# Two u units in groups of steps beside the gates, six more early ring slots, and the late slots joined in another order, in an eight-core decoder layer

## The chip, the cores and the metric

One Trainium2 chip. The program runs on all 8 cores at once, without collectives; each core reads its inputs from HBM and writes its own share of the outputs. The time is the device time of the slowest core, in microseconds (us). A measurement of this kernel can tell about 2% from no change.

## What is computed

One layer of a hybrid decoder for 512 prompt tokens and 8 sample tokens, in float32, model width 1024. Cut to what matters:

```python
h = rmsnorm(x, g_mix)
proj = h @ w_in + b_in      # q, k, v, o (1024 each), ig, fg (4 each), u (512), gate logits (2 x 1024)
# branch A: chunkwise mLSTM, 4 heads of 256, from q, k, v, ig, log_sigmoid(fg)
yA = (sigmoid(o) * headnorm(hA) * g_hn) @ w_a
# branch B: S5, 32 groups of 16 channels, 64 complex states each, a scan over the tokens
yS = gelu(Re(C s) + D * u);  yB = (yS * sigmoid(yS @ w_glu + b_glu)) @ w_b
x = x + (sigmoid(gA) * yA + sigmoid(gB) * yB) @ w_out
hf = rmsnorm(x, g_ffn)
x = x + (silu(hf @ w_ff1) * (hf @ w_ff3)) @ w_ff2       # 2816 hidden columns
y = rmsnorm(x, g_final)     # and the new states of both branches
```

## The kernel before, in words

**Tiling.** A core holds x transposed for all 520 tokens (features on partitions, 8 tiles of 128 features) and makes the dense outputs for its own 64 prompt tokens and one sample token, T = 65 rows. Every weight is therefore streamed through every core: 140 units of 128 x 1024 float32 (524 kB), numbered n = 0 to 139 in the order of use (`HOME` gives their place in HBM). The order is: two units of u (U0, U1; `AT_U`), eight of q (Q0 to Q7), two of u (U2, U3), eight of k transposed (KT, from n = 12 = `N_KT`), eight each of o (from 20 = `N_O`), gate B (28), v (36), gate A (44), w_a (52 = `N_A`), two of GLU (60), four of w_b (62), eight of w_out (66 = `N_OUT`), and 66 of the FFN (from 74 = `N_FF`).

**Precision in parts.** For 110 of the 140 units (`SPLIT`) ScalarE writes a rounded copy of the unit (w_high, `ahead` in its block, line 604), VectorE the rest (w_low, `ahead` in its block, line 926, over the unit itself), and TensorE adds three fast products in place of one slow one (`product`, line 1346; six matmuls of 512 columns for a dense unit). The other 30 are used whole (line 1344). There are three high buffers, and a fourth from KT5 on, free at `smalls_done`. Both engines work strictly down their written programs, so where a call of `ahead(k)` stands decides what a unit's preparation waits behind.

**The ring.** Units land in slots, tiles of 4 kB per partition. `ring()` (line 154) makes the table ahead of time: a queue of slots, each taken from the front and put back at the end; `JOINS` adds slots to the front when unit n is reached, since their memory is first used by other tiles. Six slots are there from the start; slot 6 joins at O6, slot 7 at GB7, slots 8 to 10 at A0, 11 to 17 at B1, 18 to 20 at FF6 and 21 to 26 at FF14. The sync engine issues all loads in order (`load(n)`, line 514): a reused slot waits until its previous unit is used up (`unit_used`), a new one for the end of the tile beneath it. So OUT0, in slot 14 over the C blocks, waits for `y_done`, the S5 output matmuls, and every later load stands behind it.

**The start.** x arrives in five DMAs (one feature tile, one, then three of two tiles, 512 kB each); U0 is issued after the second, U1 after the fifth. VectorE multiplies x by the gain (x_gained, line 943) and adds up the squares that ScalarE makes (line 615), tile by tile. TensorE does for each k the step k of the gate logits (lines 1434, 1435) and the step k - 1 of U0 (`u_step`, lines 1414, 1415), then U1 with the two matmuls of the squares (lines 1387, 1388, `ms_done`) after its first step, then the dense product of q. Behind `ms_done` ScalarE takes the roots (lines 625, 626) and VectorE runs a long list: reciprocals, own rows, gates, `take_u(0)`, w_low of Q1, `take_u(1)`, w_low of Q3, forget gates, B of the S5 branch, w_low of Q7.

**The middle.** After KT come the turned products of q (`take_gs`, `turn_g`, `take_g`), the block table of the S5 branch (line 1500), 32 matmuls that make the S5 inputs (line 1515), and then two things side by side: GpSimd's scan (`s5_scan`, lines 474 to 509), and TensorE's scores, o, gate B, v, gate A and w_a. They meet in `s5_outputs` (line 1629), after unit A5. GLU, w_b, w_out and the FFN follow.

Of the kernel before, what the change touches and what calls it, by code (L numbers as in the profile page):

```python
# [28 lines left out]
KC = D // P  # L29
# [24 lines left out]
N_KT = N_Q + KC  # L54
# [101 lines left out]
def ring():  # L156

    queue, slots, nth, before, last = [], [], [], [], {}
    for n in range(N_UNITS):
        for first, joining in JOINS:  # L160
            if n == first:
                queue = list(joining) + queue
        s = queue.pop(0)
        queue.append(s)
        slots.append(s)
        before.append(last.get(s))
        nth.append(slots.count(s))
        last[s] = n
    return slots, nth, before


SLOT, NTH, BEFORE = ring()


# [37 lines left out]
def build(nc, wst, xt, xtok, col_p, row_p, b_v, bias_gates, g_fin, wg, wk_part, wv_part, bz, cz, c_own, c_part, x_own,  # L212
          y_o, cp_o, cs_o, ns_o, m_o, s5_o):
    ctx = ExitStack()
    with ctx:
# [40 lines left out]

        RH, RL = (sb(n, [P, KC, T], dt=F32R) for n in ("rows_high", "rows_low"))
        at = cursor[0]
# [108 lines left out]
        XR, = over(at, cursor[0] - at, [("x_features", [P, KC, SLOTS])])  # L367
        XT, = over(at, cursor[0] - at, [("x_tokens", [P, SC, D])])
# [144 lines left out]
        def _(sp):  # L513
            def load(n):
                if BEFORE[n] is not None:
                    sp.wait_ge(unit_used, BEFORE[n] + 1)
                elif SLOT[n] == AFTER_STATES:
                    sp.wait_ge(xs_done, PAIRS)
                elif SLOT[n] == AFTER_MIXED:
                    sp.wait_ge(z_done, 4)  # L520
                elif SLOT[n] == AFTER_KEYS:
                    sp.wait_ge(k_done, 1)
                elif SLOT[n] == AFTER_OWN:
                    sp.wait_ge(unit_used, N_GA + KC)
# [10 lines left out]
                sp.dma_start(W[SLOT[n]][:], wst[HOME[n]]).then_inc(w_in[SLOT[n]], 16)  # L535
# [9 lines left out]
            load(AT_U[1])  # L545
# [5 lines left out]
            for n in range(AT_Q + 4, N_KT + 2):  # L551
# [3 lines left out]
            for n in range(N_KT + 2, N_O + RING):  # L555
                load(n)
# [18 lines left out]
            for n in range(N_A + 3, N_A + 14):  # L575
                load(n)
# [3 lines left out]
            for n in range(N_A + 14, N_UNITS):  # L580
                load(n)
# [7 lines left out]
        def _(act):  # L589
# [4 lines left out]
            def ahead(k):  # L594

                while split[0] < len(SPLIT) and SPLIT[split[0]] < k:
                    i = split[0]
                    n = SPLIT[i]
                    act.wait_ge(w_in[SLOT[n]], 16 * NTH[n])
# [312 lines left out]
        def _(dve):  # L912
# [413 lines left out]
        def _(pe):  # L1326
# [3 lines left out]
            def unit():  # L1330
# [7 lines left out]
                pe.wait_ge(w_in[SLOT[n]], 16 * NTH[n])  # L1338
# [73 lines left out]

            def u_step(c, k, w):
# [5 lines left out]
            def project_u(c):  # L1419
                w = unit()  # L1420
                if c >= 2:
                    pe.wait_ge(u_ready, c - 1)
                for k in range(KC):
                    if (c, k) == (1, 1):
                        squares()
# [4 lines left out]
            for k in range(KC):  # L1430
                pe.wait_ge(xg_ready, k + 1)
                for half in range(2):
                    tokens = slice(HALF * half, HALF * half + HALF)
                    mm(ps[64 * half:64 * half + 32, 2, 0:HALF], WG[:, k, 0:32], XG[:, k, tokens], start=k == 0, stop=k == KC - 1)
                    last = mm(ps[64 * half + 32:64 * half + 36, 2, 0:HALF], WG[:, k, 32:36], XG[:, k, tokens], start=k == 0, stop=k == KC - 1)
                if k == KC - 1:
                    last.then_inc(gates_done, 1)
                keep_clock(7, {0: 3, 1: 3}.get(k, 0))
                if k == 1:
                    w_first = unit()  # L1440
# [452 lines left out]
```

## Time and profile before

| | us |
|---|---|
| device time, median of 3 runs | 363.75 (362.98 to 387.81) |
| profiled execution, its own device time | 366.75 |
| span of its slowest core (core 7), first to last instruction | 365.0 |
| spans of the other seven cores | 357.8 to 363.9 |
| TensorE, matmuls, busy | 341.8 (94%) |
| VectorE busy | 262.3 (72%) |
| ScalarE busy | 200.9 (55%) |
| GpSimd busy | 138.0 (38%) |

The profile is of one execution. The span leaves 1.75 us of its device time outside, ahead of the first and behind the last instruction. Rows name the source line (L1346), the engine (PE TensorE, DVE VectorE, ACT ScalarE, POOL GpSimd, SPq the sync engine's queue) and the tiles. A square bracket at the end of a timeline row tells how long the engine was idle before it, and what ended that.

### The profile page before, as it was taken

The numbers are of one execution on the slowest core, as the hardware profiler recorded it, in microseconds if no ns is written. First come the engines' busy times: TensorE is split into PE (matmuls) and PEld (weight loads), VectorE is DVE, ScalarE is ACT, GpSimd is POOL, SyncE is SP. The second block draws the span as 40 slices with busy tenths as digits, with TensorE's granted clock in tenths as the row PEclk, the third lists the DMA queues.
The fourth block names the chain that finished last, engine by engine and source line by source line (L and its number), as shares of the span: only waits on it lengthen the run. The fifth ranks groups of instructions, "written<-read, shape, count | busy, mean of one in ns | idle before, by whom it ended". The sixth has DMA issues, their size and how long they took to land.

```text
span 365.0 us, 4730 instructions; the slowest of 8 cores (357.8 to 365.0 us)
## 1 busy us (share of the span) xinstructions
PE 341.8 (94%) x1743; PEld 219.4 (60%) x1743; DVE 262.3 (72%) x354; ACT 200.9 (55%) x287; POOL 138.0 (38%) x188
## 2 busy tenths in 40 slices
PE   8799899987999999999999996999999999999993
PEld 6366358744788668655555844754555555555662
DVE  2519998856855978442774992488778989887893
ACT  2426594556747145231492552407499777767683
POOL 2267501000019999999998995001000000000001
PEclk9899899998999999999999998998999999999998
DMA  6982494086409399399999521999999999999941
GB/s 178 306 267 81 121 308 150 0 266 190 121 2 294 138 303 328 92 319 314 316 319 332 217 58 47 314 276 284 350 329 319 325 345 351 313 320 309 340 175 31
DMA packets 23187, 86.21 MB, mean 236 GB/s; under 512 B 2688, under 2 KB 2944, under 8 KB 22524
## 3 DMA queue, kind: packets, MB, share of 16 engines
q1 hardware_dynamic: 22654, 84.46, 72.0%
q0 software_dynamic: 288, 1.22, 0.8%
q8 instruction: 14, 0.23, 0.2%
q10 hardware_dynamic: 222, 0.23, 0.2%
q14 instruction: 9, 0.07, 0.1%
HBM read 84.41 MB, written 1.48 MB: 235 GB/s over the span
## 4 chain that ended last, share of the span: by engine, by line
PE 40%; POOL 30%; DVE 7%; DMA 7%; ACT 3%; issue 2%; POOLq 0%; ACTq 0%; DVEq 0%
PE ps L1346 25%; POOL s_states L478 7%; POOL tree_product L474 7%; DMA w<-wst 7%; POOL tree_product L477 6%; POOL tree_cross L476 4%; POOL tree_cross L475 4%; PE ps L1344 3%; PE ps L1515 2%; PE ps L1414 2%; DVE w_low L926 2%; PE ps L1415 2%; ACT w_high L604 1%; PE ps L1500 1%; PE ps L1669 1%
## 5 line engine op out<-in xcount | busy, mean ns | idle before, releaser
L926 DVE TENSOR_TENSOR w_low<-w,w_high 128x1024 fp32r<-128x1024 f32 x110 | 150.0, 1391 | 35.4 <-ACT w_high L604 34.4
L604 ACT CAST w_high<-w 128x1024 fp32r<-128x1024 f32 x110 | 112.9, 1047 | 59.9 <-PE ps L1346 34.4
L1346 PE MATMUL ps<-w_high,rows_high 128*65 128x512 f32 (+1 forms) x130 | 53.4, 411 | 2.9 <-DVE w_low L926 2.8
L1346 PE MATMUL ps<-w_low,rows_high 128*65 128x512 f32 (+1 forms) x130 | 50.1, 386 | 0.0
L1346 PE MATMUL ps<-w_high,rows_low 128*65 128x512 f32 (+1 forms) x130 | 49.9, 384 | 0.0
L474 POOL TENSOR_TENSOR tree_product<-s_states,abar_powers 128x896 f32<-128x896 f32 (+11 forms) x16 | 22.9, 1429 | 52.9 <-ACT s_states L711 51.7
L909 POOL TENSOR_TENSOR x_normed<-x,g_final 65x256 f32<-65x256 f32 x2 | 1.4, 716 | 106.0 <-DVE x L1314 106.0
L1346 PEld LDWEIGHTS ps<-w_high,rows_high 128*65 128x65 f32 x130 | 18.1, 139 | 17.5 <-issue 6.5
L478 POOL TENSOR_TENSOR s_states<-s_states,tree_product 128x896 f32<-128x896 f32 (+11 forms) x16 | 26.5, 1654 | 1.3
L1346 PEld LDWEIGHTS ps<-w_low,rows_high 128*65 128x65 f32 x130 | 18.1, 139 | 11.4 <-issue 2.5
L1346 PEld LDWEIGHTS ps<-w_high,rows_low 128*65 128x65 f32 x130 | 18.0, 138 | 11.3 <-issue 0.8
L477 POOL TENSOR_TENSOR tree_product<-tree_product,tree_cross 128x896 f32<-128x896 f32 (+11 forms) x20 | 23.5, 1174 | 1.6
L1346 PE MATMUL ps<-w_high,h_own_high 128*65 128x512 f32 x46 | 20.6, 449 | 2.6 <-DVE w_low L926 2.6
L1414 PE MATMUL ps<-x_gained,w 128*128 128x257 f32 x64 | 21.0, 410 | 0.5 <-DMA w<-wst 0.5
L1415 PE MATMUL ps<-x_gained,w 128*128 128x256 f32 x64 | 19.8, 391 | 0.0
L1346 PE MATMUL ps<-w_high,hidden_high 128*65 128x512 f32 (+1 forms) x46 | 17.9, 389 | 1.6 <-DVE w_low L926 1.4
L640 ACT COPY u_by_step<-u_before 32x224 f32<-32x224 f32 x28 | 16.5, 590 | 4.7 <-DVE u_own L973 4.0
L1346 PE MATMUL ps<-w_low,h_own_high 128*65 128x512 f32 x46 | 18.6, 404 | 0.0
L1346 PE MATMUL ps<-w_high,h_own_low 128*65 128x512 f32 x46 | 18.6, 404 | 0.0
L1346 PE MATMUL ps<-w_low,hidden_high 128*65 128x512 f32 (+1 forms) x46 | 17.6, 383 | 0.0
L1346 PE MATMUL ps<-w_high,hidden_low 128*65 128x512 f32 (+1 forms) x46 | 17.6, 383 | 0.0
L1344 PE MATMUL ps<-w,h_own 128*65 128x512 f32 x36 | 17.2, 610 | 0.0
(360 smaller groups left out, 602.2 us busy)
## 6 DMA issues: line engine op xcount, KB each, us to landing
w<-wst SPq DMA_DIRECT2D x140, 512.0 KB, 15.0
x_tokens<-xtok SPq DMA_DIRECT2D x1, 2048.0 KB
x_features<-xt SPq DMA_DIRECT2D x3, 512.0 KB, 11.8
c_own_sample<-c_own SPq DMA_DIRECT2D x1, 1024.0 KB, 9.2
v_part_weights<-wv_part SPq DMA_DIRECT2D x1, 1024.0 KB, 12.1
c_part_samples<-c_part SPq DMA_DIRECT2D x1, 1024.0 KB, 11.4
out_cs<-c_part_samples POOLq DMA_DIRECT2D x1, 1024.0 KB, 9.7
q_absorbed_tokens<-bias_gates SPq DMA_DIRECT2D x2, 260.0 KB
```

The lines of the kernel that those rows point to most:

```text
L474: own.add(tt(prod, frm, a_re, ALU.mult))
L475: own.add(tt(cross[:, 0], frm[:, 1], a_ni, ALU.mult))
L476: own.do(tt(cross[:, 1], frm[:, 0], a_im, ALU.mult))
L477: own.do(tt(prod, prod, cross, ALU.add))
L478: own.do(tt(to, to, prod, ALU.add))
L604: act.copy(WH[HIGH_IN[i]][:], W[SLOT[n]][:]).then_inc(hi_ready, 1)
L640: return act.copy(by_pair[32 * j:32 * j + 32, q, cs, 0:NB], uP[32 * q:32 * q + 32, cs, j:PAST:STEP])
L926: return tt(to, whole, high.bitcast(F32), ALU.subtract)
L1344: return mm(out, rows[2], w[:, cols], start=start, stop=stop)
L1346: last = mm(out, rows[r], w[part][:, cols], start=start and t == 0, stop=stop and t == 2)
L1414: mm(ps[:, 4 + c % 2, 0:U_HALF], w[:, P * k:P * k + P], XG[:, k, 0:U_HALF], start=k == 0, stop=k == KC - 1)
L1415: last = mm(ps[:, 6 + c % 2, 0:PAST + T - U_HALF], w[:, P * k:P * k + P], XG[:, k, U_HALF:PAST + T], start=k == 0, stop=k == KC - 1)
```

## The change

It touches six places and no arithmetic.

1. U1 is issued directly behind U0, so ahead of the last three x DMAs.
2. TensorE takes gates, U0 and U1 in groups of steps: steps 0 and 1 of the gates, then of U0, then of U1; steps 2 and 3 likewise; then steps 4 to 7 of the gates, the two matmuls of the squares, and steps 4 to 7 of U0 and U1.
3. Six slots are added for a time: 27 (over rows_high and rows_low) for Q4; 28 to 31 (over x_features) for Q5, Q6, Q7, U2 and then KT5 to KT7; and slot 20, which was a late one, also from O0 to GA7 (over the B blocks). `LAST_USE` takes them out of the queue in time. Q4 has no wait, Q5 waits until all x is multiplied and squared, O0 for `rows_raw`; U3 to KT4 then take slots 0 to 5.
4. Because early and late slots over the same place share a semaphore, the load counts go by `ARRIVAL`.
5. The late slots join in another order. OUT0 to OUT5 now go into slots 5, 8, 9, 10, 6, 7 (free after A0 to A5), and only OUT6 takes slot 14 with its wait for `y_done`. V0 takes slot 7 in place of GB7, O7 slot 6 in place of O6, A0 a ring slot and A1 slot 8. The wait for `at_done` and the loads of x_own and g_final stand behind OUT5.
6. Preparation is called elsewhere: VectorE makes w_low of Q1 ahead of `take_u(0)`; ScalarE makes w_high of KT6 right after the first `take_gs` and w_high of KT7 after the second, and VectorE makes w_low of KT6 after its second `take_gs`.

```diff
-JOINS = ((0, range(RING)), (N_O + RING, range(AFTER_STATES, AFTER_MIXED)), (N_GB + 7, range(AFTER_MIXED, AFTER_VALUES)),
-         (N_A, range(AFTER_VALUES, AFTER_OWN)), (N_A + 11, range(AFTER_OWN, AFTER_MEMORY)),
-         (N_FF + 6, range(AFTER_MEMORY, AFTER_MERGE)), (N_FF + 14, range(AFTER_MERGE, SLOTS_END)))
+ON_ROWS, ON_X, ON_B, EARLY_END = SLOTS_END, SLOTS_END + 1, AFTER_MEMORY + 2, SLOTS_END + 5
+JOINS = ((0, range(RING)), (AT_Q + 4, range(ON_ROWS, ON_X)), (AT_Q + 5, range(ON_X, EARLY_END)), (N_O, (ON_B,)),
+         (N_O + 7, (AFTER_STATES,)), (N_V, (AFTER_MIXED,)), (N_A + 1, range(AFTER_VALUES, AFTER_OWN)),
+         (N_B, (AFTER_OWN,)), (N_B + 2, (AFTER_KEYS,)), (N_B + 3, (AFTER_HEADS,)), (N_OUT + 6, range(AFTER_S5, AFTER_MEMORY)),
+         (N_FF + 6, range(AFTER_MEMORY, AFTER_MERGE)), (N_FF + 13, range(AFTER_MERGE, SLOTS_END)))
+LAST_USE = {ON_ROWS: AT_Q + KC - 1, ON_B: N_GA + KC - 1, **{s: N_KT + KC - 1 for s in range(ON_X, EARLY_END)}}
...
         s = queue.pop(0)
+        while n > until.get(s, N_UNITS):
+            del until[s], last[s]
+            s = queue.pop(0)
...
                 if BEFORE[n] is not None:
                     sp.wait_ge(unit_used, BEFORE[n] + 1)
+                elif SLOT[n] == ON_X:
+                    sp.wait_ge(xg_ready, KC)
+                    sp.wait_ge(sq_ready, KC)
+                elif n == N_O:
+                    sp.wait_ge(rows_raw, 1)
...
                 if i == 1:
                     load(AT_U[0])
-            load(AT_U[1])
+                    load(AT_U[1])
...
-            for n in range(N_A + 3, N_A + 14):
+            for n in range(N_A + 3, N_OUT + 6):
                 load(n)
             sp.wait_ge(at_done, 2)
...
             ahead(N_KT + 6)
             take_gs(0)
+            ahead(N_KT + 7)
             act.wait_ge(u_ready, 4)
             stack(1, 0)
             for h in range(H):
                 if h + 1 < H:
                     take_gs(h + 1)
+                if h == 0:
+                    ahead(N_KT + KC)
...
+            ahead(AT_Q + 2)
             take_u(0)
-            ahead(AT_Q + 2)
             take_u(1)
...
                 if h == 0:
+                    ahead(N_KT + 7)
                     take_smalls()
...
-            for k in range(KC):
-                pe.wait_ge(xg_ready, k + 1)
...
-                if k:
-                    u_step(0, k - 1, w_first)
-            u_step(0, KC - 1, w_first)
-            project_u(1)
+            w_first = []
+            for ks in ((0, 1), (2, 3), (4, 5, 6, 7)):
+                for k in ks:
+                    gates_step(k)
+                    if k < 2:
+                        keep_clock(3, 3)
+                if ks[-1] == KC - 1:
+                    squares()
+                for c in range(2):
+                    if ks[0] == 0:
+                        w_first.append(unit())
+                    for k in ks:
+                        u_step(c, k, w_first[c])
```

## Rows read from the trace of the kernel before

**Rows 1.** The page's slices: 40 equal parts of the span, DMA tenths and GB/s

```profile
DMA  6982494086409399399999521999999999999941
GB/s 178 306 267 81 121 308 150 0 266 190 121 2 294 138 303 328 92 319 314 316 319 332 217 58 47 314 276 284 350 329 319 325 345 351 313 320 309 340 175 31
```

**Rows 2.** The chain that ended last, in order of time: start us, us, what

```profile
296.08 16.64 PE ps L1346 x72
...
327.28 19.44 DMA w<-wst
```

**Rows 3.** Windows: busy us of each engine, TensorE clock, DMA share, GB/s

```profile
9.50:17.70 8.20, 5.94 (x28) 2.88 (x28) 4.70 (x9) 3.84 (x8) 2.11 (x10) 0.79 0.98 304
209.50:224.50 15.00, 11.64 (x100) 6.45 (x99) 9.75 (x7) 4.98 (x7) 13.86 (x9) 0.93 0.14 39
299.80:326.80 27.00, 27.00 (x121) 15.94 (x120) 24.44 (x23) 20.31 (x22) 0.00 (x0) 1.00 1.00 327
327.30:346.70 19.40, 18.41 (x94) 11.00 (x93) 15.01 (x14) 13.03 (x14) 0.00 (x0) 1.00 1.01 328
```

**Rows 4.** ScalarE's groups, 326 to 350 us: count, busy, mean ns, idle before

```profile
L604 ACT CAST w_high<-w 128x1024 fp32r<-128x1024 f32 x15 | 15.8, 1050 | 7.7 <-DMA w<-wst 7.5 <-PE ps L1346 0.2
```

**Rows 5.** Timeline of the sync engine's queue, 198 to 240 us: start us, us, what

```profile
208.90 0.33 SPq L578 DMA_DIRECT2D x_own<-x_own  x1
...
224.46 17.07 SPq L535 DMA_DIRECT2D w<-wst  x17
```

**Rows 6.** Timeline of TensorE, 0 to 60 us, with its idle time in brackets

```profile
9.56 0.70 PE L1414 MATMUL ps<-x_gained,w 128*128 128x257 f32 x2 [0.49 <-DMA w<-wst]
...
12.90 0.41 PE L1434 MATMUL ps<-x_gained,gate_weights 128*32 128x260 f32 x1 [2.20 <-DVE x_gained L943]
...
13.47 0.70 PE L1414 MATMUL ps<-x_gained,w 128*128 128x257 f32 x2
...
26.10 0.96 PE L1388 MATMUL ps<-s_states,ones 128*128 128x448 f32 x2
26.90 0.60 PE L1414 MATMUL ps<-x_gained,w 128*128 128x257 f32 x2
...
27.77 0.59 PE L1414 MATMUL ps<-x_gained,w 128*128 128x257 f32 x2
...
37.96 0.62 PE L1346 MATMUL ps<-w_high,h_own_high 128*65 128x512 f32 x1 [1.99 <-DVE w_low L926]
...
50.07 0.44 PE L1346 MATMUL ps<-w_high,h_own_high 128*65 128x512 f32 x1 [0.65 <-DVE w_low L926]
```

**Rows 7.** Timeline of VectorE, 0 to 52 us

```profile
18.94 0.70 DVE L949 TENSOR_TENSOR s_states<-s_states 128x520 f32<-128x520 f32 x1
...
48.79 1.23 DVE L926 TENSOR_TENSOR w_low<-w,w_high 128x1024 fp32r<-128x1024 f32 x1
```

**Rows 8.** Timeline of TensorE, 77 to 98 us and 218 to 225 us

```profile
79.49 0.71 PE L1366 MATMUL ps<-column_params,q_absorbed_tokens 65*128 65x65 f32 x8 [1.52 <-DVE q_absorbed_tokens L1003]
...
86.05 0.66 PE L1346 MATMUL ps<-w_high,rows_high 128*65 128x512 f32 x1 [2.25 <-DVE w_low L926]
...
90.81 3.82 PE L1500 MATMUL ps<-column_params,bbar_powers 128*128 128x128 f32 x32
...
222.39 1.99 PE L1629 MATMUL ps<-s_states,c_blocks 128*32 128x65 f32 x64 [3.36 <-POOL s_final L509]
```

**Rows 9.** Timeline of ScalarE, 68 to 92 us

```profile
68.84 3.82 ACT L677 COPY bbar_powers<-bbar_compact 64x2048 f32<-64x2048 f32 x2 [3.86 <-DVE bbar_compact L985]
76.53 1.05 ACT L604 CAST w_high<-w 128x1024 fp32r<-128x1024 f32 x1 [3.87 <-DMA w<-wst]
```

**Rows 10.** Timeline of GpSimd, 107 to 224 us: the scan

```profile
108.41 1.72 POOL L474 TENSOR_TENSOR tree_product<-s_states,abar_powers 128x896 f32<-128x896 f32 x1 [51.69 <-ACT s_states L711]
...
188.53 0.53 POOL L478 TENSOR_TENSOR s_states<-s_states,tree_product 128x128 f32<-128x128 f32 x1
...
190.43 2.42 POOL L478 TENSOR_TENSOR s_states<-s_states,tree_product 128x64 f32<-128x64 f32 x1
```

More of the change, by code:

```diff
@@ L75, with arrival @@
     6, 7, 8, 11, 12, 13, 14, 18, 21, 27)
-JOINS = ((0, range(RING)), (N_O + RING, range(AFTER_STATES, AFTER_MIXED)), (N_GB + 7, range(AFTER_MIXED, AFTER_VALUES)),
-         (N_A, range(AFTER_VALUES, AFTER_OWN)), (N_A + 11, range(AFTER_OWN, AFTER_MEMORY)),
-         (N_FF + 6, range(AFTER_MEMORY, AFTER_MERGE)), (N_FF + 14, range(AFTER_MERGE, SLOTS_END)))
+ON_ROWS, ON_X, ON_B, EARLY_END = SLOTS_END, SLOTS_END + 1, AFTER_MEMORY + 2, SLOTS_END + 5
[4 more added lines that the diff above has]
+LAST_USE = {ON_ROWS: AT_Q + KC - 1, ON_B: N_GA + KC - 1, **{s: N_KT + KC - 1 for s in range(ON_X, EARLY_END)}}
+def arrival(s):
+    return s if s < SLOTS_END else s - SLOTS_END + AFTER_MERGE
 (H_OWN_PARTS, QUERIES_PARTS, HEADS_PARTS, S5_OUT_PARTS, S5_GLU_PARTS, MIX_PARTS, FFN_IN_PARTS) = range(1, 8)
@@ L156, in ring @@
 def ring():
-    queue, slots, nth, before, last = [], [], [], [], {}
+    queue, slots, nth, before, last, until = [], [], [], [], {}, dict(LAST_USE)
     for n in range(N_UNITS):
@@ L161, in ring @@
             if n == first:
+                assert not set(joining) & set(queue)
                 queue = list(joining) + queue
         s = queue.pop(0)
+        while n > until.get(s, N_UNITS):
+            del until[s], last[s]
+            s = queue.pop(0)
         queue.append(s)
@@ L166, in ring @@
         before.append(last.get(s))
-        nth.append(slots.count(s))
+        nth.append(sum(arrival(o) == arrival(s) for o in slots))
         last[s] = n
@@ L172 @@
 SLOT, NTH, BEFORE = ring()
+ARRIVAL = [arrival(s) for s in SLOT]
 def places(sizes):
@@ L255, in build @@
         slots_over(at, cursor[0] - at, AFTER_OWN, 1)
+        at = cursor[0]
         RH, RL = (sb(n, [P, KC, T], dt=F32R) for n in ("rows_high", "rows_low"))
+        slots_over(at, cursor[0] - at, ON_ROWS, 1)
         at = cursor[0]
@@ L367, in build @@
         XR, = over(at, cursor[0] - at, [("x_features", [P, KC, SLOTS])])
+        slots_over(at, cursor[0] - at, ON_X, EARLY_END - ON_X)
         XT, = over(at, cursor[0] - at, [("x_tokens", [P, SC, D])])
@@ L534, in load @@
                     sp.wait_ge(mixt_done, 2)
-                sp.dma_start(W[SLOT[n]][:], wst[HOME[n]]).then_inc(w_in[SLOT[n]], 16)
+                sp.dma_start(W[SLOT[n]][:], wst[HOME[n]]).then_inc(w_in[ARRIVAL[n]], 16)
             x_flat = [v.rearrange("p k n -> p (k n)") for v in (XR[:], xt)]
@@ L550, in _ @@
             sp.dma_start(BZ[:].rearrange("p c q n -> p (c q n)"), bz).then_inc(bz_in, 16)
-            for n in range(AT_Q + 4, N_KT + 2):
+            for n in range(AT_Q + 4, N_KT + 4):
                 load(n)
@@ L554, in _ @@
             sp.dma_start(BR[1:2, :], b_v).then_inc(cz_in, 16)
-            for n in range(N_KT + 2, N_O + RING):
+            for n in range(N_KT + 4, N_O + RING):
                 load(n)
@@ L579, in _ @@
             sp.dma_start(gf[:], g_fin).then_inc(xo_in, 16)
-            for n in range(N_A + 14, N_UNITS):
+            for n in range(N_OUT + 6, N_UNITS):
                 load(n)
@@ L598, in ahead @@
                     n = SPLIT[i]
-                    act.wait_ge(w_in[SLOT[n]], 16 * NTH[n])
+                    act.wait_ge(w_in[ARRIVAL[n]], 16 * NTH[n])
                     if HIGH_BEFORE[i] is not None:
@@ L1337, in unit @@
                     return WH[HIGH_IN[i]], WL[SLOT[n]]
-                pe.wait_ge(w_in[SLOT[n]], 16 * NTH[n])
+                pe.wait_ge(w_in[ARRIVAL[n]], 16 * NTH[n])
                 return W[SLOT[n]]
@@ L1411, in small_step, with gates_step @@
                         last.then_inc(smalls_done, 1)
+            def gates_step(k):
+                pe.wait_ge(xg_ready, k + 1)
+                for half in range(2):
+                    tokens = slice(HALF * half, HALF * half + HALF)
+                    mm(ps[64 * half:64 * half + 32, 2, 0:HALF], WG[:, k, 0:32], XG[:, k, tokens], start=k == 0, stop=k == KC - 1)
+                    last = mm(ps[64 * half + 32:64 * half + 36, 2, 0:HALF], WG[:, k, 32:36], XG[:, k, tokens], start=k == 0, stop=k == KC - 1)
+                if k == KC - 1:
+                    last.then_inc(gates_done, 1)
             def u_step(c, k, w):
@@ L1420, in project_u @@
                 w = unit()
-                if c >= 2:
-                    pe.wait_ge(u_ready, c - 1)
+                pe.wait_ge(u_ready, c - 1)
                 for k in range(KC):
-                    if (c, k) == (1, 1):
-                        squares()
                     if c == 3:
@@ L1428, in project_u @@
                     u_step(c, k, w)
-            for k in range(KC):
-                pe.wait_ge(xg_ready, k + 1)
[L1432 to L1440, printed above, removed]
-                if k:
-                    u_step(0, k - 1, w_first)
-            u_step(0, KC - 1, w_first)
-            project_u(1)
+            w_first = []
[11 more added lines that the diff above has]
+                        u_step(c, k, w_first[c])
             pe.wait_ge(rb_ready, 1)
```

## The prediction

> **What bounds the kernel now.** I read the slices first, to see where the loads stand still [rows 1]. The DMA engines are nearly full in the last third (slices 26 to 38) and have holes ahead of it: near nothing in slices 8 and 12, and little in slices 23 to 25. So no single engine bounds the whole, and each stage has to be asked for itself. The chain of waits says what ends last [rows 2]: from 327 us to 347 us it is "DMA w", and before that TensorE. The windows confirm the tail [rows 3]. From 299.8 to 326.8 TensorE is busy 27.0 of 27.0 us and the DMA share is 1.00; from 327.3 to 346.7 the DMA share is still full, but TensorE has 18.4 us of 19.4. In that stretch ScalarE's 15 copies stand idle 7.5 us for the landing of their unit [rows 4]. The FFN thus begins with units in stock and uses it up by about 325 us. A unit takes TensorE 16.64 / 12 = 1.387 us [rows 2], while at 327 GB/s it lands every 524 kB / 327 = 1.60 us [rows 3].
>
> Why is there no more stock? From 209.5 to 224.5 us the DMA share is 0.14 [rows 3]. The sync engine issues x_own at 208.90 and nothing of w until 224.46 [rows 5], just behind the S5 outputs, which began at 222.39 after 3.36 us of waiting for GpSimd's scan [rows 8]: OUT0 wants the slot that they free.
>
> Before 108 us another thing bounds. The scan starts at 108.41, when the last S5 input is copied [rows 10], and runs to 222; TensorE works on from the same inputs to 219.0 [rows 8]. So what comes earlier at 108 comes earlier throughout. Up to there TensorE stands idle 2.20, 1.99, 0.65 [rows 6], 1.52 and 2.25 us [rows 8].
>
> **The start (changes 1, 2, 6).** U1 lands ahead of the last three x parts. At 304 GB/s [rows 3] its 524 kB cost them 1.7 us, so gate step 2 moves from 12.90 [rows 6] to 14.6. U0 landed by 9.56 [rows 6], so U1 is there at about 11.3, and TensorE does four u steps in the wait for x, where it did one. A gate step takes 13.47 - 12.90 = 0.57 us, a u step 27.77 - 26.90 = 0.87 [rows 6]. From 14.6 it does gate steps 2 and 3 (1.1), four u steps (3.5), gate steps 4 to 7 (2.3) and the squares' matmuls (1.0): 22.5 us. x and squares allow this: the last sum of squares ends at 19.6 [rows 7], so at 21.3 with the delay. Before, the squares' matmuls ended at 26.10 + 0.96 = 27.06 [rows 6]. That is 4.5 us earlier at full clock. But the granted clock over 9.5 to 17.7 us was 0.79, a mix of its two levels, 1.2 and 2.4 GHz, after idle time [rows 3, 6]. The lower one cost 0.21 x 8.2 = 1.7 us there; my 22.5 has it nowhere, and after the change TensorE still has idle time ahead of x's third part. With it 2.8 us are left, and I take 2.5. The eight u steps that are now behind the squares (6.9 us) are no loss: the roots, reciprocals and gates of VectorE run beside them, and U1 ends at about 32.
>
> VectorE then decides. Behind the roots it works without a gap until w_low of Q7 at 48.79 + 1.23 = 50.02 [rows 7], and TensorE waits for it. That list has the same members in another order, so it ends 2.5 us earlier. The wait of 1.99 us at Q1 goes, as Q1's w_low no longer stands behind `take_u(0)` and TensorE comes with more work in hand; but what TensorE gains there it loses again ahead of Q7, where it now waits longer than 0.65 us. Early landing of Q4 to Q7 is worth nothing by itself here, for the same reason. Term: 2.5 us. Bounds: 4.5 (no half clock, nothing late); -1 if two more half-clock stretches follow from the longer waits.
>
> **KT and the turned q (changes 3, 6).** KT5's slot was U3's, so it lands when ScalarE has long been idle: 3.87 us until 76.53 [rows 9]. Behind that one copy stand w_low, the copy that the first turn waits for (1.52 us), and w_high of KT6 and KT7 behind eight small copies, for which TensorE waits 2.25 us [rows 8]. After, KT5 to KT7 lie in slots 28 to 30, whose units (Q5 to Q7) are used up by 52 us. ScalarE is free at 68.84 + 3.82 = 72.7 [rows 9] and a copy takes it 1.05 [rows 4], a w_low 1.23 [rows 7]. In the clock of before, KT5 is copied by 73.7 and split by 75.1 (VectorE has `take_u(3)` first); KT6 is copied after the first `take_gs` and split by 79.9, KT7 behind four more small copies by 83.7. TensorE wants them at about 80.3, 82.2 and 83.6, so no wait is left. Besides, the matmul after the wait of 2.25 took 0.66 us, the same one at 50.07 only 0.44 [rows 6, 8]: a stretch at the lower level, worth some 1.5 us. So the table's matmuls, at 90.81 before [rows 8], begin 1.52 + 2.25 + 1.5 = 5.3 us earlier. ScalarE then comes 0.7 us late with the first table copy, since its small copies no longer fall in idle time: term 4.6 us. Bounds: 2.0 (only the second wait goes) and 5.3.
>
> **The middle (changes 3, 5).** O1 to O5 load earlier, V0 to GA7 one unit earlier; TensorE had no wait there, so nothing at either end: 0, bounds -1 and 1. x_own and g_final are issued about 10 us later than 208.90, and are wanted by the residual sum behind w_out, some 40 us after that: 0.
>
> **The tail (change 5).** OUT0 to OUT5 follow A0 to A5, which TensorE ends one by one up to 219.0 [rows 8], at 1.4 to 1.9 us each, so they are issued from about 210.6 on and six units land in the hole: 6 x 1.60 = 9.6 us of stock more when OUT6 starts as OUT0 did. Before, 20 of the 66 FFN units were left to TensorE at 327 us (19.44 / 1.60 = 12 steps in the chain's piece and the eight behind it), each short of 1.60 - 1.387 = 0.21 us: 4.3 us. 9.6 covers it. What is late next is TensorE itself at 1.387 us a unit, with VectorE (24.4 of 27.0 us busy [rows 3]) close behind. The turns of the last hidden columns keep a little of it: term 4.0 us. Bounds: 0, and 4.6.
>
> **Sum.** 2.5 + 4.6 + 0 + 4.0 = 11.1 us. In the profiled execution: 366.75 - 11.1 = 355.65, with a span of 353.9. The median of the runs stood 3.0 below that execution; against it the time is 363.75 - 11.1 = 352.65, so 352.7 us, or 3.1% less. The kernel's other cores are at most 7 us shorter and have the same waits, so another may become the slowest but not by much.
>
> **Rivals.**
> *The start gives nothing.* U1 ahead of x starves TensorE for 1.7 us more, and longer idle times bring more time at the lower clock. For it: 0.79 in the first stage [rows 3]. Against: VectorE's list hangs on the squares alone, and half of the eight u steps ahead of them are now done in time that was idle. Time 352.7 + 2.5 = 355.2.
> *The tail stays.* VectorE's w_low becomes the pace: at 1.23 us [rows 7] plus the hidden layer's share it has 2.6 us to spare in 27 [rows 3]. Or the six units land late, when their DMAs run slower than 1.60 us each. Time 352.7 + 4.0 = 356.7; with the first rival too, 359.2.
> *More than that.* The stretches at the lower clock vanish in the slowest core, and it loses a further 3 to 4 us: 349.
> *Slower.* The scan of GpSimd stretches. It is 114 us long [rows 8, 10], and its members' times depend on VectorE: a sum of 64 elements a partition took 2.42 us at 190.43, one of 128 elements 0.53 at 188.53 [rows 10]. Each such blockage costs 1.9 us. Six more in a scan eat the 11.1 us; ten give 371.7. It decides once the scan is longer than 125 us. Against: VectorE has the same operations beside the scan as before, only some 10 us earlier together with it. The Trainium skill (SBUF — State Buffer, Who interferes with whom) says that a VectorE instruction with two SBUF inputs contends with a GpSimd instruction that reads SBUF, and that the second one waits out the first. By that rule w_low, with two inputs, is the blocker, and the number of w_low beside the scan is what to count; the change adds none, so the rule would leave the sum as it is, unless their places fall worse.
> *It does not do what it says.* If OUT0 to OUT5 still stood behind another wait, this is the second rival.
>
> **How the numbers follow.** The forecast 0.51 (350.5 to 355), start lost 0.16, tail lost 0.12, both 0.07, more than the sum 0.10, the slower one 0.04. The likeliest gives 352.7. The range goes from the deeper case to between the last two losses: 349 to 358. About 2% (below 356.5, above 371.0) can be told from no change: faster 0.80, same 0.17, slower 0.03.
>
> **What would show it.** Squares' matmuls ended near 24.5 us; no wait of TensorE at Q1, and a longer one at Q7; no wait for KT5 to KT7; the scan starting near 101 us and 114 us long; the DMA share well above 0.14 ahead of the S5 outputs; in the last 30 us ScalarE's copies waiting for TensorE, not for a landing. Wrong it is if the scan starts after 104 us, if it grows, or if the copies still wait for landings.

## The result, and the profile after

The changed kernel takes 382.1 us (median of 4 runs, 381.61 to 383.17), the kernel before 364.11 (4 runs, 362.98 to 387.81) on the same chip. The ratio is 1.0526, 95% interval 1.0472 to 1.0581: slower by 5%. The forecast was 352.7, in a range of 349 to 358.

One thing has to be said to read any number below: in some executions of the kernel before (that of 387.81 us by its time, as its clocks are not on record), and in all executions of the change here, one or more pairs of cores show a granted TensorE clock of 0.81 of full speed over a long stretch, and I call such a pair slowed and an execution without one undisturbed.

The profile after, each core: span and mean granted clock.

```profile
core 0: 380.5 us, clock 0.902
core 1: 378.7 us, clock 0.897
core 2: 380.6 us, clock 0.897
core 3: 378.0 us, clock 0.900
core 4: 356.6 us, clock 0.972
core 5: 359.7 us, clock 0.970
core 6: 359.7 us, clock 0.970
core 7: 357.0 us, clock 0.979
```

Two kinds of core run the same program. Cores 4 to 7 end at 357 to 360 us, where the eight cores of before took 357.8 to 365.0; cores 0 to 3 are some 20 us longer. Span times mean clock is a rough estimate of the span at full speed: 380.5 x 0.902 = 343 us for core 0, 359.7 x 0.970 = 349 for core 5. By it the slowed core loses 37 us to its clock against core 5's 11, and has 6 us less of everything else, since a slower TensorE waits less for the others: its S5 outputs, at 242.96, followed without idle time. The windows of the profile after show where it loses them, core 0 first, then core 5 (columns as in [rows 3]).

```profile
57.00:67.00 10.00, 10.00 (x49) 7.46 (x49) 8.15 (x16) 3.46 (x4) 0.00 (x0) 0.81 0.03 14
80.00:190.00 110.00, 108.08 (x463) 76.24 (x462) 65.34 (x92) 46.77 (x84) 74.56 (x73) 0.81 0.55 181
204.00:217.00 13.00, 12.69 (x45) 6.89 (x44) 12.60 (x12) 8.94 (x16) 12.77 (x6) 0.81 0.98 319
220.00:240.00 20.00, 19.56 (x186) 14.02 (x184) 11.65 (x22) 9.01 (x16) 0.00 (x0) 1.00 0.30 102
...
57.00:67.00 10.00, 10.00 (x57) 7.64 (x55) 8.45 (x14) 3.46 (x4) 0.00 (x0) 1.00 0.02 7
80.00:190.00 110.00, 108.90 (x533) 75.51 (x531) 72.05 (x91) 52.15 (x93) 83.83 (x84) 1.00 0.72 232
```

Both are busy throughout, and core 0 issues 463 matmuls where core 5 issues 533. The clock is 0.81, between its two usual levels of 1.2 and 2.4 GHz, in the three windows shown between 57 and 217 us (from 70 to 75 and from 198 to 201 us it is even 0.50), and 1.00 over 220 to 240 us with TensorE as busy. TensorE's timeline of core 0 shows the fall itself, in the middle of U2, a run of 128x128 matmuls that had begun at 50.24:

```profile
55.88 0.59 PE L1449 MATMUL ps<-x_gained,w 128*128 128x257 f32 x2
56.31 0.66 PE L1450 MATMUL ps<-x_gained,w 128*128 128x256 f32 x2
56.80 0.70 PE L1449 MATMUL ps<-x_gained,w 128*128 128x257 f32 x2
```

TensorE does not wait there; the same pair of matmuls takes 0.70 us for 0.59.

The undisturbed core 5 shows what the rest of the change did. First its start: VectorE, GpSimd and TensorE.

```profile
38.15 1.21 DVE L1065 TENSOR_TENSOR_SCAN cum_f<-ones,log_f_valid 4x512 f32<-4x512 f32 x1
42.90 0.69 DVE L1070 TENSOR_TENSOR bbar_compact<-b_blocks 128x512 f32<-128x512 f32 x1 [3.54 <-POOL s_setup L909]
...
45.74 1.23 DVE L951 TENSOR_TENSOR w_low<-w,w_high 128x1024 fp32r<-128x1024 f32 x1
...
38.22 1.52 POOL L897 TENSOR_SCALAR minus_im_powers<-abar_powers 128x144 f32<-128x144 f32 x1
...
42.55 0.26 POOL L909 TENSOR_SCALAR s_setup<-s_setup 128x16 f32<-128x16 f32 x1
...
20.49 0.96 PE L1414 MATMUL ps<-s_states,ones 128*128 128x448 f32 x2
...
35.29 0.44 PE L1372 MATMUL ps<-w_high,h_own_high 128*65 128x512 f32 x1 [0.96 <-DVE w_low L951]
...
47.02 0.69 PE L1372 MATMUL ps<-w_high,h_own_high 128*65 128x512 f32 x1 [4.98 <-DVE w_low L951]
```

The squares' matmuls end at 21.45 (L1388 ended at 27.06, [rows 6]), but VectorE then stands idle 3.54 us for the constants that GpSimd prepares for the S5 branch (s_setup), and TensorE 4.98 us at Q7. At Q3 TensorE waits 0.96 us for w_low, where it had no wait on core 7 before. In the kernel before, no core's VectorE waited for s_setup for more than 0.04 us: GpSimd had its list ready at 38.34, with the same operation at 0.58 us where it is 1.52 above (timeline of GpSimd, kernel before):

```profile
32.71 0.58 POOL L872 TENSOR_SCALAR minus_im_powers<-abar_powers 128x144 f32<-128x144 f32 x1
...
38.08 0.26 POOL L884 TENSOR_SCALAR s_setup<-s_setup 128x16 f32<-128x16 f32 x1
```

Then, still core 5 after: ScalarE's copy of KT5, the scan's first operation, TensorE at the S5 outputs and behind them, the sync engine's queue, and ScalarE between 320 and 344 us.

```profile
71.20 1.04 ACT L626 CAST w_high<-w 128x1024 fp32r<-128x1024 f32 x1
...
102.28 1.73 POOL L491 TENSOR_TENSOR tree_product<-s_states,abar_powers 128x896 f32<-128x896 f32 x1 [53.95 <-ACT s_states L736]
...
216.25 1.99 PE L1659 MATMUL ps<-s_states,c_blocks 128*32 128x65 f32 x64 [3.36 <-POOL s_final L526]
...
204.47 8.78 SPq L557 DMA_DIRECT2D w<-wst  x6
...
218.32 27.87 SPq L557 DMA_DIRECT2D w<-wst  x17
...
L626 ACT CAST w_high<-w 128x1024 fp32r<-128x1024 f32 x18 | 18.8, 1051 | 4.1 <-PE ps L1372 3.8
```

And its windows around the S5 outputs, over 209.5 to 224.5 (as in [rows 3]) and 215 to 229 us:

```profile
209.50:224.50 15.00, 11.64 (x90) 6.48 (x89) 5.45 (x7) 4.31 (x6) 7.88 (x5) 0.69 0.94 283
215.00:229.00 14.00, 12.76 (x85) 6.60 (x86) 4.44 (x9) 2.82 (x4) 2.46 (x4) 0.51 0.91 285
```

KT5 is copied with no wait for its landing (3.87 us in [rows 9]). The scan starts at 102.28 for 108.41 and is 113.9 us long (102.28 to 216.20), so it did not stretch. Six loads of w_out go out at 204.47, and the hole in the DMA share is filled, 0.94 for 0.14. Late in the FFN ScalarE waits 3.8 us for TensorE and no longer for landings (7.5 us in [rows 4]). Against that, TensorE waits 3.36 us for the scan and is then at the lower level, 0.51, over 215 to 229. The kernel before had 1.00 on its core 5 in the same window, behind a wait of 0.86:

```profile
215.00:229.00 14.00, 13.14 (x115) 8.20 (x115) 8.56 (x12) 5.52 (x10) 3.82 (x4) 1.00 0.61 191
```

### The profile page after: what moved, and what is told of

The parts are those of the page before. It is cut to its first block, busy times and chain, and to the rows that moved or that the text cites. A ratio compares the mean times of both kernels' runs of the same rounds, so it can differ in the third digit from the quotient of the medians.

```text
span 380.6 us, 4731 instructions; the slowest of 8 cores (356.6 to 380.6 us)
## 1 busy us (share of the span) xinstructions
PE 362.4 (95%) x1743; PEld 234.9 (62%) x1743; DVE 257.2 (68%) x354; ACT 201.4 (53%) x287; POOL 134.4 (35%) x188
## 4 chain that ended last, share of the span: by engine, by line
PE 79%; DVE 6%; POOL 5%; DMA 3%; ACT 3%; issue 1%; SPq 1%; ACTq 0%; DVEq 0%; POOLq 0%
PE ps L1372 36%; PE ps L1370 7%; DVE w_low L951 5%; PE ps L1599 4%; PE ps L1555 4%; PE ps L1580 4%; PE ps L1545 3%; DMA x_features<-xt 3%; PE ps L1449 3%; POOL s_setup L858 2%; PE ps L1450 2%; PE ps L1625 2%; PE ps L1649 2%; PE ps L1392 1%; ACT w_high L626 1%
## 5 line engine op out<-in xcount | busy, mean ns | idle before, releaser
L951 DVE TENSOR_TENSOR w_low<-w,w_high 128x1024 fp32r<-128x1024 f32 x110 | 147.7, 1372 | 38.4 <-ACT w_high L626 36.3
L491 POOL TENSOR_TENSOR tree_product<-s_states,abar_powers 128x896 f32<-128x896 f32 (+11 forms) x16 | 21.6, 1351 | 64.4 <-ACT s_states L736 63.2
L1372 PE MATMUL ps<-w_high,h_own_high 128*65 128x512 f32 x46 | 23.1, 502 | 8.0 <-DVE w_low L951 8.0
L495 POOL TENSOR_TENSOR s_states<-s_states,tree_product 128x896 f32<-128x896 f32 (+11 forms) x16 | 24.3, 1517 | 1.3
L1449 PE MATMUL ps<-x_gained,w 128*128 128x257 f32 x64 | 22.3, 433 | 1.1 <-DMA w<-wst 1.1
L1450 PE MATMUL ps<-x_gained,w 128*128 128x256 f32 x64 | 21.3, 416 | 0.0
L1372 PE MATMUL ps<-w_low,h_own_high 128*65 128x512 f32 x46 | 20.3, 440 | 0.0
L1372 PE MATMUL ps<-w_high,h_own_low 128*65 128x512 f32 x46 | 20.1, 438 | 0.0
L1370 PE MATMUL ps<-w,h_own 128*65 128x512 f32 x36 | 19.4, 675 | 0.0
L1372 PEld LDWEIGHTS ps<-w_high,h_own_high 128*65 128x65 f32 x46 | 7.1, 154 | 17.7 <-DVE w_low L951 12.1
```

Source lines behind the costliest of these rows:

```text
L491: own.add(tt(prod, frm, a_re, ALU.mult))
L495: own.do(tt(to, to, prod, ALU.add))
L951: return tt(to, whole, high.bitcast(F32), ALU.subtract)
L1370: return mm(out, rows[2], w[:, cols], start=start, stop=stop)
L1372: last = mm(out, rows[r], w[part][:, cols], start=start and t == 0, stop=stop and t == 2)
L1449: mm(ps[:, 4 + c % 2, 0:U_HALF], w[:, P * k:P * k + P], XG[:, k, 0:U_HALF], start=k == 0, stop=k == KC - 1)
```

## The experiments

How often a pair is slowed differs from chip to chip, so each number stands beside the kernel before on its own chip. "Slowed" counts executions with at least one core below a mean clock of 0.93; the two cores of a pair (0-1, 2-3, 4-5, 6-7) always went together (189 pairs in 109 of 216 executions). Ratios are over undisturbed executions, against the kernel before, and leave out those over 1.5% above the fastest of their kernel: two of e1's four, one of e8's six, one of g4's seven. With them the ratios are 0.994, 0.996 and 0.993.

| chip | kernel | slowed | ratio (95%) |
|---|---|---|---|
| B | before | 2 of 13 | |
| B | e1_q7_early | 0 of 4 | 0.9859 (0.9756 to 0.9962) |
| B | e2_before_q7_late | 1 of 4 | 1.0203 (1.0133 to 1.0273) |
| B | e3_start_undone | 0 of 4 | 0.9853 (0.9804 to 0.9901) |
| B | e4_start_only | 5 of 11 | 0.9984 (0.9952 to 1.0017) |
| C | before | 18 of 31 | |
| C | r1 and r2, the change | 14 of 14 | none undisturbed |
| C | e7_q7_filled | 4 of 4 | none undisturbed |
| C | f1, as e1 | 5 of 6 | one, 361.58 us |
| C | f4, as e4 | 4 of 4 | none undisturbed |
| C | e6_out_behind_y | 5 of 10 | 0.9950 (0.9923 to 0.9976) |
| C | e8_scan_wait_filled | 5 of 11 | 0.9942 (0.9881 to 1.0002) |
| C | e9_groups_undone | 4 of 7 | 0.9950 (0.9844 to 1.0055) |
| D | before | 3 of 24 | |
| D | g1_late_all | 7 of 7 | none undisturbed |
| D | g2_late_odd | 2 of 8 | 0.9895 (0.9849 to 0.9941) |
| D | g3, as e3 | 2 of 11 | 0.9926 (0.9888 to 0.9965) |
| D | g4_start_undone_late_odd | 4 of 11 | 0.9914 (0.9874 to 0.9954) |
| E | before | 4 of 11 | |
| E | h1_late_by_pairs | 8 of 8 | none undisturbed |
| E | h2_late_even | 7 of 8 | one, 360.81 us |

**Is it the idle time ahead of Q7?** e1 calls w_low of Q7 ahead of the wait for GpSimd's constants, in the change; e2 puts it later in the kernel before.

```diff
+            ahead(AT_Q + KC)
             dve.wait_ge(s5_pool, 3)
...
-            ahead(AT_Q + KC)
             own.add(tt(av[:]
```

> The changed kernel, with VectorE's w_low of Q7 made ahead of its wait for GpSimd's S5 setup (it stood 3.5 us in that wait, and TensorE 5.0 us idle until 47.0 us). Theory A (that idle time, with the lower clock after it and the full load that all cores take up together at 51 us, is what brings the granted clock of 0.81 that four cores of the changed kernel show from 56 to 218 us): the 0.81 is gone in most runs, every core between 350 and 358 us, device time 355 to 360 us. Theory B (the 0.81 comes from the denser work of the start as such: gates, U0 and U1 without a pause in all cores): 0.81 from about 50 us in every run, device time 377 to 384 us, at most 4 us below the changed kernel.

> The kernel before, with one thing moved: VectorE's w_low of Q7 stands behind the two maxima of the gate rows, some 5 us later, so that TensorE idles about 5.5 us at about 50 us. Nothing else of the change. Theory A: the granted clock of 0.81 comes in most runs, device time 380 us and over. Theory B: no 0.81 beyond the kernel before's own share of runs; the time is that of before plus 4 to 6 us (the idle time and one stretch at the lower level), 367 to 371 us.

Neither slowed a pair often: 0 of 4 and 1 of 4. e2 costs 2%, 372.5 to 375.3 us where I had expected at most 371, so time at Q7 is on the path. e1's four executions took 359.1 to 366.8 us, 0.6% below before on average, which can't be told from nothing. On chip B this looked like the cause removed.

**Which part carries it?** e3 is the change with the whole start of before, e4 the kernel before with the changed start.

> The changed kernel with the start of before: U1 issued behind x, gates and U0 step by step, squares behind U1's first step, w_low of Q1 behind take_u(0). The slots, the joins and the later preparation stay as changed. Both theories A and B: TensorE waits under 1.5 us for Q7, and no 0.81 in most runs; device time 353 to 358 us. A third theory C (the 0.81 comes from the early landing of units or from the KT stage without its two waits, so from the part that this kernel keeps): 0.81 in most runs and over 375 us.

> The kernel before with only the start changed: U1 behind U0, the groups of steps, w_low of Q1 ahead of take_u(0). Slots and joins as before, so Q4 to Q7 land as their slots come free. Theories A and B: 0.81 in most runs and a device time of 383 to 390 us, since VectorE again waits for GpSimd's setup and TensorE 4 to 5 us for Q7. Theory C: no 0.81, and the time within 3 us of the kernel before.

The start alone changes the undisturbed time by nothing, 0.9984, so its term is 0.6 us with an interval of 1.8 to -0.6; and it brings the slowed pairs, 5 of 11 against 2 of 13. That share is neither the "most runs" nor the "no 0.81" that I had expected. All else in the change, without the start (e3), is 1.5% below before: 360.0 to 362.7 us, above my 353 to 358. Over all five versions chip B does not tell the new start from the old: 5 of 15 executions slowed (e1, e4) against 3 of 21 (before, e2, e3).

**The same on chip C, which slows pairs more often.** r1 is the change; e7 fills the wait for Q7 with 20 matmuls on ones; f1 repeats e1 and f4 repeats e4.

```diff
+            def fill(k):
+                if k == KC - 2:
+                    pe.wait_ge(u_ready, 2)
+                    keep_clock(7, 20)
-            dense((0, 1), own_h, parts=H_OWN_PARTS)
+            dense((0, 1), own_h, parts=H_OWN_PARTS, between=fill)
```

> The changed kernel itself, on the chip on which the four kernels so far ran, since that one had the granted clock of 0.81 in only 5 of 11 executions of the kernel with the changed start alone, and the changed kernel had it in 5 of 5 elsewhere. If the 0.81 belongs to the change as a whole: it comes in most executions, device time about 382 us. If it was the other chip's: in under half, and the others take 358 to 362 us.

> The changed kernel, with 20 matmuls on constant tiles (about 4.6 us) between Q6 and Q7, where TensorE idled 5.0 us; nothing else is moved, so Q7 and all behind it come at the same time. Theory A (the idle time and the resumption bring the 0.81): no 0.81 in most executions, 355 to 360 us. Theory B (the denser start brings it, a further filling makes it no better): 0.81 in as many executions as in the changed kernel, 377 to 384 us.

> The kernel e1_q7_early once more, on the chip of this call, beside the changed kernel itself. It had no 0.81 in 4 executions on a chip where the kernel before had it in 2 of 13; the kernel with the wait filled (e7_q7_filled) had it in 4 of 4 on another, where the kernel before had it in 13 of 23. Theory A (the wait for Q7 or its length): far fewer executions with 0.81 than r2_change_again. Theory B: about as many.

> The kernel e4_start_only once more (the kernel before with the changed start alone). Theory B: as many executions with 0.81 as the changed kernel has. Theory D: as many as the kernel before has; a share in between would say that start and rest add up.

In e7 the wait at Q7 is down to 0.82 us, behind filling matmuls (TensorE, core 0):

```profile
42.86 4.63 PE L1404 MATMUL ps<-ones 128*128 128x128 f32 x40
48.31 0.44 PE L1372 MATMUL ps<-w_high,h_own_high 128*65 128x512 f32 x1 [0.82 <-DVE w_low L951]
```

All 4 of its executions had a slowed pair, and f1 had 5 of 6. So the fall does not need the idle time ahead of Q7, and e1's 0 of 4 on chip B was that chip or luck. The wait has a cost of its own: the slowed executions of e7 and four of f1's five took 374.8 to 377.7 us, those of r1 378.9 to 384.9. In r1 the fall comes at another place. Windows of core 0, then one of core 7:

```profile
57.00:67.00 10.00, 10.00 (x57) 7.81 (x56) 7.89 (x16) 3.46 (x4) 0.00 (x0) 1.00 0.11 45
110.00:184.00 74.00, 74.00 (x282) 48.35 (x282) 40.48 (x41) 21.13 (x28) 70.50 (x76) 0.81 0.74 229
220.00:262.00 42.00, 42.00 (x219) 24.89 (x219) 18.08 (x30) 14.89 (x24) 0.56 (x1) 0.80 0.81 237
271.00:301.00 30.00, 29.89 (x135) 17.11 (x134) 24.57 (x27) 23.09 (x27) 0.00 (x0) 1.00 1.00 313
...
110.00:184.00 74.00, 74.00 (x335) 48.31 (x334) 48.38 (x48) 27.67 (x41) 70.97 (x67) 1.00 0.87 270
```

It is at 1.00 over 57 to 67 us, falls by 110 us, in the scores (the first 32 matmuls of 128x128 on x_gained run from 102.51 to 109.5), and is back at 1.00 by 271. In every profile that has one, the slowed stretch is 158 to 163 us long, wherever it begins: 56 to 218 above, 110 to 269 here.

**Are the groups of TensorE's steps the cause, or the tail?** e9 undoes only TensorE's start order (the early load of U1 and the early w_low of Q1 stay). e6 is e3 with OUT0 waiting for y_done again. e8 is e3 with Q7 early and 15 filling matmuls ahead of the wait for the scan. r2 is the change once more.

```diff
-         (N_B, (AFTER_OWN,)), (N_B + 2, (AFTER_KEYS,)), (N_B + 3, (AFTER_HEADS,)), (N_OUT + 6, range(AFTER_S5, AFTER_MEMORY)),
+         (N_B, (AFTER_OWN,)), (N_B + 2, (AFTER_KEYS,)), (N_B + 3, (AFTER_HEADS,)), (N_OUT, range(AFTER_S5, AFTER_MEMORY)),
...
             def s5_outputs():
+                keep_clock(5, 15)
                 pe.wait_ge(scan_pool, 1)
```

> The kernel with the start undone (e3_start_undone), with one thing more undone: the slots over the C blocks join at OUT0 again, so that OUT0 and all behind it wait for the S5 outputs. If the tail's term of 4.0 us is right, it takes 4 us more than e3_start_undone (365 us), and ScalarE's last 15 copies wait for landings again. If the tail gave nothing: 361 us as that one.

> A candidate: the start of before, slots and joins as changed, w_low of Q7 ahead of the wait for GpSimd's setup, and 15 matmuls on constant tiles ahead of TensorE's wait for the scan. In e3_start_undone core 1 idled there and then had the lower clock level from 215.6 to 229.2 us. If that is what is left to gain: no lower level behind 215 us, every core under 356 us, 356 to 358 us device time against 361. If those matmuls only delay the S5 outputs in cores that come late: 361 us or more.

> The changed kernel with TensorE's order of the start as before (a gate step and a u step in turn, U1 and the squares behind), all else as changed, U1's early load and w_low of Q1 too. Theory B (the groups of u steps bring the granted clock of 0.81): no more executions with 0.81 than the kernel before has on this chip, and 358 to 362 us in the others. Theory D (it is what the whole change makes of the stages behind): 0.81 in nearly all, 377 to 385 us.

> The changed kernel once more, as the measure for the three beside it: 0.81 in most executions on any chip if it is the change's, 378 to 385 us; if this chip has it seldom, 358 to 362 us.

On chip C the kernels with grouped steps had a slowed pair in 27 of 28 executions (r1, r2, e7, f1, f4); those with the old order in 14 of 28 (e6, e8, e9), as the kernel before with 18 of 31. e9 differs from the change in the order of TensorE's steps alone (the squares and the constant matmuls among them included), so that order, or the times that follow from it, is what raises the share: U2 begins at 52.1 to 54.8 us in e9's profile, at 48.6 to 50.3 in that of the change. Its undisturbed executions took 364.5 to 367.6 us, not the 358 to 362 that I had expected.

The device times give no clear size for the tail. e6 stands at 0.9950 on chip C, and e3 and g3, which have it, at 0.9853 and 0.9926 on two others; but on chip C itself e8 and e9 have it and stand at 0.9942 and 0.9950. The profiles say more. In e6 ScalarE waits for landings again at the end (core 7, 320 to 350 us), and each core takes 142.4 to 144.7 us from its first S5 output matmul to its end, as before (140.8 to 143.4). In e8 all eight take 137.6 to 138.2 us, with the wait for the scan filled (core 1, 215 to 229 us):

```profile
L626 ACT CAST w_high<-w 128x1024 fp32r<-128x1024 f32 x19 | 19.9, 1049 | 9.3 <-DMA w<-wst 9.3
...
215.00:229.00 14.00, 13.95 (x131) 9.70 (x130) 6.77 (x10) 3.73 (x6) 5.67 (x5) 1.00 0.93 277
```

In the change, the undisturbed cores took 139.1 and 140.1 us where the lower level behind the scan lasted 3.4 and 6.8 us, and 143.4 where it lasted 13.7. So the tail is worth 3 to 5 us a core, and the lower level behind the wait for the scan can take all of it back. e8's time shows none of this gain, since another core decided it: core 4 was at 0.50 over 61 to 77 us and began its scan at 108.6.

**Are the two cores of a pair in step?** In the profiles so far, the cores of a pair that fell near 110 us had begun the S5 inputs within 1.3 us of one another in all ten cases; of the 42 pairs that never fell, 30 were further apart. g1, g2, h1 and h2 test that: the change with 14 small matmuls (32 x 32, 128 columns) ahead of the scores, on all cores, on the odd ones, on cores 2, 3, 6 and 7, and on the even ones.

```diff
+            with pe.If(late_v > 0):
+                for _ in range(14):
+                    mm(ps[0:32, 4, 0:P], ones[0:32, 0:32], ones[0:32, :], start=True, stop=True)
             for i in range(SC):
```

> The change, with TensorE doing 14 small matmuls (32x32, 128 columns, some 0.2 us each, near 3 us) ahead of the scores on every core. Theory of step: both cores of a pair are moved alike, so nothing changes in how often a pair falls to 0.81: nearly all executions again, 379 to 385 us, onset 3 us later than the 109.5 of before. Rival (only the load of each core by itself counts): the same. Undisturbed cores as in the change, since TensorE waits for the scan later on.

> The same, but only cores 1, 3, 5 and 7 do the small matmuls. Theory of step: the scores of the two cores of a pair begin some 3 us apart, and pairs that far apart did not fall in any profile, so at most a third of the executions have a pair at 0.81 from about 109 us, and the others take 360 to 365 us. Rival (each core's own load decides): nearly all executions fall, as in the run with all cores delayed.

> The change with the whole start of before, again. If its gain is that of the KT stage and the tail: executions without a pair at 0.81 take 360 to 363 us, 3 to 5 us below those of the kernel before on the same chip. How often a pair falls: as in the kernel before, since TensorE's start order is its; 0 of 4 on the first chip was then its low share.

> The same with the small matmuls ahead of the scores on the odd cores. Theory of step: fewer executions with a pair at 0.81 than without them, and undisturbed ones at 360 to 364 us. Rival: as many as in the run without. A fall at 19 or 56 us is not touched by it.

> The change, with the 14 small matmuls ahead of the scores on cores 2, 3, 6 and 7. If what counts is the step of the two cores of a pair: both are moved alike, so nearly all executions fall again, 379 to 385 us. If it is the step of a die or of the chip: as few as with the odd cores delayed (2 of 8), and the others at 358 to 362 us.

> The same on cores 0, 2, 4 and 6. By either reading the two cores of a pair are some 3 us apart, so at most a third of the executions fall and the others take 358 to 363 us. If the odd cores had been delayed to effect for another reason (they begin later anyway, or the chip was a quiet one), this one falls in most executions.

The delay took 3.24 us. It did not move the fall: I had expected it 3 us later in g1, and cores 0 to 3 there fell at 108.5 to 108.9 us, as r1's at 109.5 to 109.7, though their scores began later (104.2 to 104.9 for 101.5 to 102.5). In g2, core 0 goes straight to the scores and its partner core 1 begins them 4.4 us later:

```profile
100.36 7.07 PE L1559 MATMUL ps<-q_absorbed,x_gained 128*128 128x256 f32 x32
...
101.57 3.24 PE L1555 MATMUL ps<-ones 32*32 32x128 f32 x28
104.74 5.45 PE L1559 MATMUL ps<-q_absorbed,x_gained 128*128 128x256 f32 x24
```

On chip D a slowed pair came in 7 of 7 executions with all cores delayed and in 2 of 8 with the odd ones delayed, and those left undisturbed take 1.05% less than before. On chip E, both cores of every second pair delayed: 8 of 8. So far the theory of step holds, though in h1's profile cores 6 and 7 fell at 110 us with 1.5 us between their S5 inputs. The even cores delayed: 7 of 8, against what I expected. Its profile has one slowed pair, cores 6 and 7, and that was down before it reached the delay (window of core 7, then of core 0):

```profile
57.00:67.00 10.00, 10.00 (x51) 7.50 (x50) 8.21 (x14) 3.46 (x4) 0.00 (x0) 0.81 0.00 1
...
57.00:67.00 10.00, 10.00 (x57) 7.79 (x56) 8.46 (x17) 3.46 (x4) 0.00 (x0) 1.00 0.09 36
```

In h1's profile too, on the same chip, four of the six slowed cores fell at 56 us. A fall there is out of reach of a delay at 101 us. Besides, odd cores come later by themselves here (by 0.8 to 2.5 us at the S5 inputs in h2's three other pairs), so that delaying the even ones left the two 0.8 to 2.4 us apart, where g2 had 2.0 to 4.4. Whether either explains 7 of 8 was not tried, and g2 and h2 ran on different chips. For the old order g4 against g3 (4 of 11, 2 of 11) shows no gain from the delay.

## Why the prediction was wrong

**The step that failed is the forecast's only use of the clock.** I gave it terms where TensorE had idled ("two more half-clock stretches follow from the longer waits") and took 1.00 for granted elsewhere, since the profiled execution of before had it. The change loses 20.8 us on core 0 against core 5 to a fall that follows no idle time. None of my cases held it; the slower one, at 0.04, named GpSimd's scan, which kept its 114 us. There was a sign beside the profile: one of three runs of before took 387.81, 24 us above the median. I read the median and one trace, and asked of no part of the change whether it would make that run more frequent. TensorE's groups do: 27 of 28 against 14 of 28 on chip C. The versions with the groups on D and E agree unless one core of each pair is delayed (g1 7 of 7, h1 8 of 8); chip B alone would not have shown it.

**The start, 2.5 us: gave nothing** (e4: 0.6, interval -0.6 to 1.8). The matmuls of the squares came at 21.45, even earlier than my 22.5, no wait was left at Q1, and Q7's grew, as forecast. What failed is "it ends 2.5 us earlier". VectorE's list waited for another engine, GpSimd's s_setup, ready at 42.81 for 38.34. I had left GpSimd out of the start. The list did end 3.0 us earlier than on core 7 before (46.97 for 50.02), but core 7 was the late one: on five other cores it had ended at 46.4 to 47.2 already. That the other cores "have the same waits" was a false reading of mine, and both this term and the next were sized on the one late core. With VectorE's operations running earlier beside it, single ones of its own take longer: 1.52 us at L897 for 0.58 at L872. The rule of the Trainium skill that I had cited (SBUF — State Buffer, Who interferes with whom) is that a VectorE instruction with two SBUF inputs contends with a GpSimd instruction that reads SBUF. These rows fit it: L897, begun at 38.22, ends at 39.74, just behind VectorE's L1065 (38.15 to 39.36). I applied the rule to the scan and not to the stage whose order was changed. That it is the cause here was argued from the rows, not tried by itself.

**KT, 4.6 us: the mechanism held, the size did so against the late core only.** The waits at the first turn and at KT6 are gone and the scan starts 6.1 us earlier than on core 7 before (102.28 for 108.41). But 5 of the other cores had started it at 103 to 105 before, so they gain less; e6, which has this step and neither the start nor the tail, takes 0.50% less, 1.8 us (0.9 to 2.8).

**The middle, 0:** right within its bounds at the loads; but TensorE, now ahead of GpSimd, waits 3.4 to 3.8 us for the scan on all four undisturbed cores, as only cores 3 and 7 had before (the others 0.8 to 2.1), and on core 5 the lower level behind it takes (1.00 - 0.51) x 14 = 6.9 us of full clock. My sum had no such term. From the S5 outputs to the end core 5 takes 143.4 us where e8's cores, with the wait filled, take 137.6 to 138.2; so it costs some 5 us there, more than KT saved (1.8 us by e6).

**The tail, 4.0 us: right in its mechanism.** The six loads went out at 204.47, the share was 0.94, ScalarE waits for TensorE at the end. By the profiles of e6 and e8 it is worth 3 to 5 us a core where no lower level follows the scan, and on core 5 nothing of it was left. In the device times it can't be told from nothing on chip C.

**The sum.** Undisturbed, the change's start undone gives 1.5% and 0.7% on two chips, and g2, the change with its odd cores delayed, 1.05% (3.8 us, 2.1 to 5.5): not 11.1. So without the fall it would still have been at about 360, above my range, nearest to the case in which the start and the tail give nothing (359.2), though for other reasons than those rivals had named.

## What to carry to other kernels

Look at the granted clock of every core and at the spread of the runs before costing a change on an eight-core kernel: a part that makes a rare 20 us event frequent outweighs all the waits it removes. Where a list of one engine is moved earlier, ask of each of its waits who supplies it and whether that engine now runs beside other work. Size a term on several cores: the slowest one's waits were not those of the others. A share that differs from chip to chip (2 of 13, 3 of 24, 4 of 11, 18 of 31 for one kernel) has to be compared on one chip, and 0 of 4 says little. Of the versions run, the change with the whole start of before is the one to keep: 0.9853 and 0.9926 of the time before, which is within 2%, with no more slowed executions (2 of 15) than the kernel before on the same chips (5 of 37).

## What was not expected of the hardware

A granted clock of 0.81 of full speed, for 158 to 163 us in every profile that has it, on both cores of a pair and never on one alone. Of 21 slowed pairs in the profiles, 20 fell with TensorE at work on x in runs that are mostly 128x128 float32 matmuls: at 19 us (e4, in the gate steps behind U0 and U1), at 56 to 57 (U2), and at 106 to 113 (the scores). One fell at 36 us in g1, in the q product with its 128x65 tiles, 6 us behind the last 128x128 run. The cost was 12 to 24 us against undisturbed executions of the same kernel and chip; five executions lost 27 to 52 us, with mean clocks down to 0.80, and none of those was profiled. The Trainium skill (TensorE: Matmul & The Clock Gate, Part 1) describes a peak-current limiter that sets the clock to 13/16, which is 0.8125 and agrees with the 0.81; it says that this takes the whole die and is held while the load lasts. Here it took cores 0 and 1 and left 2 and 3 at 1.00 over 110 to 184 us (r1), and it let go at 218 us while TensorE stayed 98% busy (19.56 of 20 us at 1.00); the measurement decides. Why the order of TensorE's first 30 us raises the share of falls that come 30 to 80 us later stays open. That the two cores of a pair must be in step for a fall near 110 us is borne out by g2 beside g1, left in doubt by h2, and not shown.
